# A hybrid attention/Fourier layer on eight cores: adaLN vectors summed on the vector engine, and four moves in the order of work

**Profiler page.** How to read it: one execution, slowest core, us unless ns; L and a number is a source line. 1 busy time by engine, 2 the same in 40 slices (tenths; PEclk the granted TensorE clock), 3 DMA queues, 4 the chain that set the end, 5 groups by cost and what they waited for, 6 DMA issues and landing times.

```text
span 1704.5 us, 27990 instructions; the slowest of 8 cores (1696.0 to 1704.5 us)
## 1 busy us (share of the span) xinstructions
PE 1571.7 (92%) x9252; PEld 784.1 (46%) x9252; DVE 721.5 (42%) x1138; ACT 566.8 (33%) x942; POOL 419.4 (25%) x238
## 2 busy tenths in 40 slices
PE   0179999999999999999999999999999999999996
PEld 0035344445766666444444444444444444444442
DVE  0057687775232222466133333333333333333236
ACT  1036155335888887005311111111111111111232
POOL 1001035432100010030404422443134422442130
PEclk9979999999999999999999999999999999999998
DMA  7999988647956698646344366354645365445704
GB/s 142 155 247 280 164 136 154 101 74 109 180 105 104 122 174 134 164 60 90 59 65 76 56 94 93 56 80 70 99 62 84 54 99 79 71 63 86 124 37 161
DMA packets 90685, 185.82 MB, mean 109 GB/s; under 512 B 3888, under 2 KB 63024, under 8 KB 86832
## 3 DMA queue, kind: packets, MB, share of 16 engines
q0 software_dynamic: 78640, 142.65, 54.1%
q1 hardware_dynamic: 11904, 41.39, 7.4%
HBM read 318.28 MB, written 8.39 MB: 192 GB/s over the span
## 4 chain that ended last, share of the span: by engine, by line
PE 75%; DMA 9%; DVE 9%; issue 3%; ACT 2%; POOL 1%; DVEq 0%; POOLq 0%; SPq 0%; ACTq 0%
PE psum L283 74%; DMA arena<-w_ada 5%; DVE arena L290 4%; DVE arena L641 2%; DMA arena<-qkg 2%; DMA arena<-x_own 1%; PE psum L287 1%; DMA arena<-w 1%; DVE arena L296 1%; POOL arena L290 1%; DVE arena L431 1%; ACT arena L643 0%; ACT arena L645 0%; ACT arena L428 0%; DVEq L127 0%
## 5 line engine op out<-in xcount | busy, mean ns | idle before, releaser
L283 PE MATMUL psum<-arena 128*128 128x512 bf16 (+5 forms) x8572 | 1539.1, 347 | 103.4 <-DMA arena<-w_ada 50.6
L283 PEld LDWEIGHTS psum<-arena 128*128 128x128 bf16 (+3 forms) x8572 | 743.7, 99 | 868.2 <-issue 158.6
L290 DVE TENSOR_TENSOR arena<-psum,arena 128x512 f32<-128x512 f32 (+2 forms) x602 | 408.9, 715 | 636.1 <-PE psum L283 594.0
L290 POOL TENSOR_TENSOR arena<-arena 128x2048 bf16<-128x2048 bf16 (+1 forms) x104 | 312.0, 3014 | 345.9 <-DMA arena<-w 243.2
L1086 ACT ACTIVATE arena<-psum 128x512 f32<-128x512 f32 x128 | 75.3, 588 | 660.7 <-PE psum L283 660.7
L844 ACT ACTIVATE arena<-psum 128x768 bf16<-128x768 f32 x288 | 226.4, 810 | 42.9 <-PE psum L283 35.6
L280 POOL DMA_DIRECT2D arena<-w_ada x48 | 35.1, 733 | 387.5 <-PE psum L283 341.4
L290 DVE TENSOR_TENSOR arena<-arena 128x256 f32<-128x256 f32 (+3 forms) x163 | 104.5, 641 | 28.4 <-ACT arena L1153 10.8
L391 ACT ACTIVATE arena<-arena 128x2048 bf16<-128x2048 f32 x26 | 49.6, 1909 | 181.5 <-DVE arena L290 99.0
L280 POOL DMA_DIRECT2D arena<-w x24 | 25.4, 1057 | 284.2 <-PE psum L283 255.2
L1088 ACT ACTIVATE arena<-arena 128x512 bf16<-128x512 f32 x128 | 80.6, 630 | 12.3 <-ACT arena L1086 0.7
(11 more groups left out here) (44 smaller groups left out, 261.6 us busy)
## 6 DMA issues: line engine op xcount, KB each, us to landing
arena<-w_ada POOLq DMA_DIRECT2D x48, 1024.0 KB, 14.0
arena<-w POOLq DMA_DIRECT2D x24, 2048.0 KB, 17.0
arena<-x_own SPq DMA_DIRECT2D x16, 1024.0 KB, 17.8
arena<-w_in POOLq DMA_DIRECT2D x7, 2048.0 KB, 20.1
arena<-w POOLq DMA_DIRECT2D x8, 1536.0 KB, 13.3
arena<-x_oth SPq DMA_DIRECT2D x8, 1024.0 KB, 13.0
out<-arena SPq DMA_DIRECT2D x16, 512.0 KB, 3.0
arena<-w_out POOLq DMA_DIRECT2D x3, 2048.0 KB, 18.8
```

The source lines that it names most:

```text
L283: S.add('pe', lambda e, o_=out, l=lhsT, r=rhs, a=start, b=stop, kw=kw: e.matmul(o_, lhsT=l, rhs=r, start=a, stop=b, **kw), reads=reads, wr ...
L290: S.add(eng, lambda e, o_=out, a=in0, b=in1, op=op: e.tensor_tensor(out=o_, in0=a, in1=b, op=op), reads=reads, writes=writes)
```

**Starting point.**

| | before |
|---|---|
| time, median of 3 (range) | 1705.59 us (1704.03 to 1711.31) |
| the profiled execution's own time / its span | 1706.0 us / 1704.5 us |
| spans of the cores | 1696.0 to 1704.5 us |
| busy over the span | PE 1571.7, DVE 721.5, ACT 566.8, POOL 419.4 us |
| 0 to 60 us | PE 3.8, DVE 3.4, ACT 7.4 us busy, 142 GB/s |
| 400 to 700 us (attention starts at 405, its last exp at 673.5) | PE 288.2, ACT 228.1, DVE 93.1 us busy |
| granted TensorE clock, 400 to 520 / 520 to 700 us | 0.99 / 1.00 |

**Computes.**

```python
mod_lat = silu(c) @ w_ada + b_ada          # (B, 6*2048): sh1, sc1, gt1, sh2, sc2, gt2 (m = 0..5)
h = rmsnorm(x, g1) * (1 + sc1) + sh1       # context: the same with its own vectors
q, k, v, u = split(h @ w_in)               # 1536 | 512 | 512 | 512
q, k = rope(rmsnorm(q, q_g)), rope(rmsnorm(k, k_g))      # context keys without rope
attn = softmax(q @ [kc; k]^T * 128**-0.5) @ [vc; v]      # 12 query heads, 4 kv heads
four = real(fft2(u, axes=(positions, group channels))) @ w_f     # 4 groups of 128
x = x + gt1 * (concat(attn, four) @ w_out)
h2 = rmsnorm(x, g2) * (1 + sc2) + sh2
x = x + gt2 * (relu(h2 @ w1)**2 @ w2)
out = rmsnorm(x, final_g)
```

**Change tried.**

- The sign change of the rope gains (a small DVE operation that needs the `qkg` transfer) moves from ahead of all other DVE work to behind the fourth tile of the v projection.
- The modulations m = 2, 3, 5 are no longer matmuls of a 32-column stationary. DVE multiplies 128 rows of `w_ada` by their column of silu(c) and adds them to a 128x2048 float32 accumulator, in two halves of 1024; 16 such pairs give a modulation. TensorE then sums over the partitions: by a matmul with a matrix of ones, four of 512 columns, for m = 2 and 5, and by 16 matmuls with two columns of ones for m = 3. The bias is one row, loaded into a zeroed accumulator and fetched some steps ahead, where it was a full 128-row tile.
- Flips use bank 7 and no longer exclude the open Fourier groups; they come one step later in a unit, and the last flip stands behind the first tile of the output projection.
- The first eight Fourier fillers (the folded weights) are emitted between the first and the second scores; the others start at step 10 instead of 36 and leave a step free behind each closed group.

```diff
@@ -229,6 +229,7 @@
         stat = AV(o, 1408); o += 1408
         fcol = AV(o, 72); o += 72
         dcol = AV(o, 64); o += 64
+        SF = AV(o, 64); o += 64
         assert o <= 6.5 * KB
         base = 6.5 * KB
         WB = [AV(base, 16 * KB, BF16), AV(base + 16 * KB, 16 * KB, BF16)]
@@ -323,10 +324,10 @@
             x_load(t)
         dma('sp', qkg, qkg_d[:, :, :], 'c_qkg', writes=['qkg'])
         swn = qkg.rearrange("p (b c) (a f d) -> p b c a f d", b=2, a=2, f=2)[:, :, 1, :, 0, :]
-        S.add('dve', lambda e: e.tensor_scalar(out=swn, in0=swn, scalar1=-1.0, scalar2=None, op0=ALU.mult), writes=['qkg'])
         S.add('dve', lambda e: e.memset(STP, 0.0), writes=['sT'])
         S.add('act', lambda e: e.activation(out=STP[:, :, 0:2], in_=ccol_t.rearrange("p (k r) -> p k r", r=2), func=AF.Silu),
               reads=['ccol'], writes=['sT'])
+        S.add('act', lambda e: e.activation(out=SF, in_=ccol_t.rearrange("p (k r) -> p k r", r=2)[:, :, 0], func=AF.Silu), reads=['ccol'], writes=['sF'])
         S.add('dve', lambda e: e.memset(V1[:, :, :, 128:129], 1.0), writes=['V%d' % c for c in range(18)])
 
         def load_ada(m, p, slots, tag, after=()):
@@ -474,6 +475,8 @@
 
         for t in range(NT):
             vbank[t] = project(t, 4)
+            if t == 3:
+                S.add('dve', lambda e: e.tensor_scalar(out=swn, in0=swn, scalar1=-1.0, scalar2=None, op0=ALU.mult), writes=['qkg'])
             if t + 2 < NT:
                 x_flip_pe(t + 2)
                 x_flip_ev(t + 2)
@@ -766,14 +769,14 @@
         ON = [AV(o_, 768, BF16) for o_ in (G(7, 1536), G(8, 1536))]
         ABT = [AV(G(10 + i), 2 * KB, BF16).rearrange("p (a n) -> p a n", a=2) for i in range(2)]
         wcs = AV(G(12), 2 * KB, BF16).rearrange("p (g d) -> p g d", g=8)
-        MODROW2 = AV(G(13), 2 * KB)
+        ONESF = AV(G(13), 512)
         ALT = AV(G(14), 2 * KB, BF16)[0:1, :]
         ACC = [AV(P0, 8 * KB), AV(P0 + 8 * KB, 8 * KB)] + [AV(QT0 + t * 8 * KB, 8 * KB) for t in range(6)]
         E0 = QT0 + 48 * KB
         assert E0 + 12 * KB <= P0
         GT1 = AV(T0 + 4 * KB, 8 * KB)
         GT2 = AV(T0 + 12 * KB, 8 * KB)
-        for k in (['mixT_%d' % t for t in range(8)] + ['on0', 'on1', 'wcs', 'alt']
+        for k in (['mixT_%d' % t for t in range(8)] + ['on0', 'on1', 'wcs', 'alt', 'onesf']
                   + ['pt%d' % i for i in range(4)] + ['abt%d_%d' % (i, j) for i in range(2) for j in range(2)]):
             S.alias(k, ALLH)
         S.alias('modrow', ALLH)
@@ -791,9 +794,52 @@
         GH = NQH // NKV
         TBANK = 6
 
+        def ada_cols(m, p0, acc):
+            hk = ['gt%dh%d' % (m, h) for h in range(2)]
+            if m != 3:
+                for k in hk:
+                    S.alias(k, ['gt%d' % m])
+                S.add('dve', lambda e: e.memset(acc, 0.0), writes=['gt%d' % m])
+                dma('sp', acc[0:1, :], bgate_d[0:1, 0 if m == 2 else 1, :], 'gt%d' % m, writes=['gt%d' % m])
+                for _ in range(4):
+                    yield
+            for kc in range(16):
+                pi, a = p0 + kc // 2, kc % 2
+                i = pi % 4
+                for h in range(2):
+                    hs = slice(h * 1024, (h + 1) * 1024)
+                    rk = ['adb%d' % i, 'sF'] + (['gt%d' % m] if m != 3 else [])
+                    if m == 3 and kc == 0:
+                        S.add('dve', lambda e, hs=hs, i=i, a=a, kc=kc: e.tensor_scalar(out=acc[:, hs], in0=ADA2[i][:, a, hs], scalar1=SF[:, kc:kc + 1], scalar2=None, op0=ALU.mult),
+                              reads=rk, writes=[hk[h]])
+                    else:
+                        S.add('dve', lambda e, hs=hs, i=i, a=a, kc=kc: e.scalar_tensor_tensor(out=acc[:, hs], in0=ADA2[i][:, a, hs], scalar=SF[:, kc:kc + 1], in1=acc[:, hs],
+                                                                                              op0=ALU.mult, op1=ALU.add), reads=rk, writes=[hk[h]])
+                    if h == 0 and a == 0 and kc > 0:
+                        refill()
+                    yield
+            refill()
+            if m == 3:
+                for q in range(4):
+                    for i in range(4):
+                        kc = q * 4 + i
+                        mm(PS(7)[:, kc * 2:kc * 2 + 2], acc[:, kc * 128:(kc + 1) * 128], ONESF[:, 0:2], True, True, [hk[kc // 8], 'onesf'], ['ps7'])
+                tt('dve', modcol[:, m], PS(7)[:, 0:32].rearrange("p (j r) -> p j r", r=2), bcol[:, m].unsqueeze(2).to_broadcast([128, 16, 2]), ALU.add,
+                   ['ps7', 'bcol'], ['modcol%d' % m])
+                yield
+                S.alias('gt5', hk)
+            else:
+                for jb in range(4):
+                    js = slice(jb * 512, (jb + 1) * 512)
+                    mm(PS(7), ONESF, acc[:, js], True, True, [hk[jb // 2], 'onesf'], ['ps7'])
+                    copy('dve', acc[:, js], PS(7), ['ps7'], ['gt%d_%d' % (m, jb)])
+                    yield
+
+        S.add('dve', lambda e: e.memset(ONESF, 1.0), writes=['onesf'])
+
         def ada_rest():
-            for m in ADAORD:
-                yield from ada_gen(m, ADA2, 'adb', 7, MODROW2, SELR, {2: GT1, 5: GT2}.get(m), refill)
+            for n, m in enumerate(ADAORD):
+                yield from ada_cols(m, n * 8, GT1 if m == 2 else GT2)
 
         def fourier():
             tb = 'ps%d' % TBANK
@@ -870,10 +916,10 @@
         def flip_O(ui):
             qt, kh = units[ui]
             for g in range(GH):
-                tr(PSB(TBANK)[:, g * 128:(g + 1) * 128], ON[ui % 2][:, g * 128:(g + 1) * 128], ident,
-                   reads=['on%d' % (ui % 2), 'ident'], writes=['ps%d' % TBANK])
+                tr(PSB(7)[:, g * 128:(g + 1) * 128], ON[ui % 2][:, g * 128:(g + 1) * 128], ident,
+                   reads=['on%d' % (ui % 2), 'ident'], writes=['ps%d' % 7])
             copy('dve', mixT[:, kh * GH:(kh + 1) * GH, qt * 128:(qt + 1) * 128],
-                 PSB(TBANK)[:, 0:GH * 128].rearrange("p (g n) -> p g n", g=GH), ['ps%d' % TBANK], ['mixT_%d' % qt])
+                 PSB(7)[:, 0:GH * 128].rearrange("p (g n) -> p g n", g=GH), ['ps%d' % 7], ['mixT_%d' % qt])
 
         g_ada, g_four = ada_rest(), fourier()
         def prefetch_wo():
@@ -890,8 +936,11 @@
         flips = []
         four_st = [None]
         hold = [0]
-        NADA = 73
+        NADA = 114
         emit_S(0)
+        for _ in range(8):
+            four_st[0] = next(g_four)
+        assert four_st[0] is None
         emit_S(1)
         for k, (ui, pr) in enumerate(steps):
             if k + 2 < len(steps):
@@ -902,28 +951,25 @@
                 qk_back(NQK - 3 + (k - 4) // 2)
             if k in (2, 5):
                 v_bias(k // 4)
-            if k == 28:
-                for kk in ['gt2', 'gt5'] + ['gt%d_%d' % (m, j) for m in (2, 5) for j in range(4)]:
+            if k == 10:
+                for kk in ['gt2', 'gt3h0', 'gt3h1', 'gt5'] + ['gt%d_%d' % (m, j) for m in (2, 5) for j in range(4)]:
                     S.alias(kk, late)
-                dma('sp', GT1, bgate_d[:, 0, :], 'gt2', reads=['on0'], writes=['gt2'])
-            if k == 100:
-                dma('sp', GT2, bgate_d[:, 1, :], 'gt5', reads=['on0'], writes=['gt5'])
-            if pr == 2 and ui > 0:
+            if pr == 3 and ui > 0:
                 flips.append(ui - 1)
-            if k >= 16 and (k - 15) * NADA // (len(steps) - 16) > (k - 16) * NADA // (len(steps) - 16):
+            if k >= 12 and (k - 11) * NADA // (len(steps) - 14) > (k - 12) * NADA // (len(steps) - 14):
                 next(g_ada, None)
-            elif flips and four_st[0] != 'open':
+            if flips:
                 flip_O(flips.pop(0))
-                hold[0] = 1
             elif hold[0]:
                 hold[0] = 0
-            elif four_st[0] != 'end' and k >= 36:
+            elif four_st[0] != 'end' and k >= 10:
                 four_st[0] = next(g_four, 'end')
+                if four_st[0] is None:
+                    hold[0] = 1
                 if four_st[0] == 'end':
                     prefetch_wo()
             if pr == NPAIR - 1:
                 norm_O(ui)
-        flip_O(len(units) - 1)
         assert four_st[0] == 'end' and not flips
         for _ in g_ada:
             pass
@@ -1033,6 +1079,8 @@
                 for mc in range(16):
                     mm(PS(bank), mixT[:, mc, t * 128:(t + 1) * 128], wsl[mc][0], mc == 0, mc == 15,
                        ['mixT_%d' % t, wsl[mc][1]], ['ps%d' % bank])
+                if cb == 0 and t == 0:
+                    flip_O(len(units) - 1)
                 tm = tm_i[0] % 4
                 tm_i[0] += 1
                 ca = slice(cb * 512, (cb + 1) * 512)
@@ -1048,7 +1096,7 @@
                         for i in range(4, 8):
                             norm2_x(i, n2[i])
             if cb == 0:
-                OLDH = (['pt%d' % i for i in range(4)] + ['on0', 'on1', 'wcs', 'alt', 'selr', 'ft', 'wof0', 'wof1', 'modrow', 'ccm', 'scm', 'wfm']
```

(5 more changed lines are left out.)

**Forecast.** After the start, transfers bind up to about 127 us; in attention TensorE sets the pace, with ScalarE close behind. The terms 7 + 14 - 3 + 1 = 19 us off 1705.6 give 1686 us, range 1674 to 1698 us.

**Outcome.** New time over old: 0.996, so close to no change.

The changed kernel took 1702.16 us (median of 20) against 1707.26 us for the kernel before, a difference of 5 us. By the ratio, 0.996 (95% interval 0.9951 to 0.997), it is 0.4% faster, inside the half per cent that counts as no change, where 1686 us was forecast. Medians are over all executions, and ratios leave out the few in which the cores of a die ran at a lower clock. The profiled execution took 1703.75 us, its span 1702.2 us.

What follows compares the result with a forecast made beforehand.

Steps and rivals of the forecast that it cites:

- The expected gain in attention: Attention, paced by TensorE: 14 us from modulation matmuls removed, less 3 us for late DVE evictions.
- move work without removing it: nothing: Fourier weights emitted earlier, between the first scores: claimed to give 0 us.
- 3 us for evictions that a busier DVE would do late: Attention: DVE's evictions for flips and Fourier come later, some in TensorE's way, costing 3 us.
- The 16 column sums: Modulation m = 3: 16 small float32 matmuls stand in for 4; 24 more weight loads cost about 5 us.
- The start: Kernel start: DVE's first instruction no longer waits for the rope gains, so the hole in the transfers closes, 7 us off.
- The matmuls taken away: Attention: 192 narrow modulation matmuls, 19.2 us of TensorE, go; 14 us left after about 5 us for added weight loads.
- the price of the sums: DVE in attention: 96 operations of 1024 elements at an estimated 1.22 us each, 117 us.
- DVE as the brake: Attention: sums exceed 1.22 us, DVE sets the pace and holds PSUM banks; 15 us longer, 1714 us; chance of slower 0.04.
- The last flip: Output projection: the last flip placed behind one of its tiles gives 1 us.

Runs made afterwards that it cites:

- the kernel made to tell: Kernel before plus later sign change, dft_alt first, eight Fourier fillers between first scores, last flip behind a projection tile, no sums on DVE: 1701.6 us, ratio 0.9981.

**Why the prediction was wrong.**

**Main cause.** The forecast was 19 us less, and 0.4% came (5 us by the medians, 7 by the ratio). The expected gain in attention was real, and it was given back in three holes: stretches of attention in which TensorE stood still or worked at half its clock. Two were opened by the change's own reordering, the third by the form of one of the new sums. With the three mended and everything else left, the kernel took 1677.2 us, ratio 0.9837 against 0.996, and attention took 252.3 us instead of 273.9 (268.4 before).

- At 418 us TensorE waited 10.4 us for a 2 KB row of constants, queued behind 4 MB of `w_ada` and now needed 26 steps earlier. Moving the row to the front alone gave 12.8 us.
- At 570 us DVE waited 8.6 us for a piece of `w_ada`, and TensorE 6.6 us for DVE. The prefetch of `w_out` and x had been issued at 536.6 us into the `w_ada` stream instead of at 617.0 us behind it. Moving it back alone gave 10.1 us.
- At 589 us sixteen two-column float32 matmuls stood in one place between two steps; ScalarE waited 4.4 us and the clock fell. Spreading them over four places alone gave 6.3 us, of which a part is a shorter wait for `w_ada`.

Together they gave 21 us by the ratios and 25 by the medians. Some 3 to 4 us of each gain lie ahead of attention and are not explained by the edits, so the prices of the single holes are rough. What attention shows by itself, 21.6 us, is not touched by that.

**The step that failed** is the sentence that the earlier Fourier weights "move work without removing it: nothing". Beside 3 us for evictions that a busier DVE would do late, it is all that the forecast says of the moved Fourier work, and nothing in it asks when that work starts and ends. Work that moves takes its data needs and its transfers along. The Fourier part started at step 10, before its last operand had landed, and ended at step 136 instead of 225, because a modulation filler no longer takes a Fourier filler's place (`elif` became `if`). The prefetch hangs on that end. A kernel that had only the small moves and kept the modulations on TensorE showed the second hole too, with eight Fourier fillers moved: TensorE waited 8.7 us for `w_ada`, and the kernel took 1701.6 us where 1695.8 had been reached without those moves. The 16 column sums were priced by TensorE's time for their weight loads alone (5 us; they were busy for 4.4), and the fall of the clock behind them was not counted.

**The start** was the right mechanism and too small: 7 us forecast, 10.9 us measured with the sign change alone (0.9936), all of it kept to the end. Transfers stood still for two slices of 3 us, but moved only 80 to 149 GB/s in the four behind them, where the changed kernel moved 161 to 176. Over the six slices that is 1.5 MB less, which at the changed kernel's rate there (166 GB/s) is an estimated 9 us. The forecast counted the hole and not its edge.

**The matmuls taken away and the price of the sums** were about right. One sum of 1024 took 1.275 us where 1.22 was forecast (the row that the forecast names, 692 ns for 512, gives 1.38 when doubled; how it came to 1.22 it doesn't say). DVE was busy for 200 us of 300. The forecast's own terms, 117 on top of 93, are 210 of 300 or 70%, and not the "about 80%" it states. With the holes mended attention took 16.4 us less than with the sign change alone, where 11 (14 less 3) were forecast. How much of the 16.4 belongs to the sums, and how much to the flips' own bank and the other moves, stays open: the kernel made to tell opened a hole of its own. So without the holes the forecast of 1686 us would have been some 9 us too high, still inside its range.

**DVE as the brake**, the rival named in the forecast (attention 15 us longer, 1714 us), is refuted as a cause. With the same sums on DVE and the holes mended, attention took 252.3 us, and TensorE's waits for DVE in it came to 5.6 us, nearly all ahead of the first steps, where the kernel before had waited 3.5 us for DVE too. In the second hole DVE was the link by which a late transfer reached TensorE.

**The last flip** behind a projection tile: from the last exp to the end, as means of the eight cores, 1026.5 us after and 1029.9 before, against 1 us forecast. Of the other kernels, four with the flip behind the tile took 1026.3 to 1027.7 us and the one without it (the sign change alone) 1030.4; the kernel with all three holes mended took 1029.5, with two cores some 7 and 13 us longer than the rest. So about 3 us came, but no run moved the flip alone, and how much is the flip's is not shown.

**The clock** made each hole dearer. The granted clock was at 1.00, the 2.4 GHz level, when TensorE stopped at 418 us, and at 0.50 (1.2 GHz) from 422 to 434 us, with TensorE at work in the last six of these microseconds. Behind the column sums, at 594 to 598 us, the exps of 0.81 us followed one another at 1.29 us. The Trainium skill, "TensorE: Matmul & The Clock Gate", section "What's actually happening", has these two levels and says that activity releases the throttle; the holes at 418 and 570 us, where TensorE stood still first, agree. The one at 589 us is less plain by that page: the profile shows TensorE busy for 2.00 of 2.00 us at 590 to 592 us, with two-column matmuls and their weight loads, while the clock fell to 0.86 and then 0.50. In the kernel with only the prefetch moved it fell again there (0.98 and 0.85 in two slices of 10 us), with no stall ahead. Why it falls there is not shown.

**What to carry to other kernels.**

When work moves, list what it reads and what is triggered by its end, and find both in the transfers' queue: a 10 us stall here came from a row of 2 KB behind 4 MB, another from a prefetch that came 80 us too early. A stream with a deadline (here one piece of `w_ada` per 7 us, 4 slots deep) is not to be joined by 4 MB without one; tie a prefetch to the end of that stream and not to the end of whatever frees its buffer. Where a diff turns an `elif` into an `if`, count through the loop when each stream now ends. At the start of a kernel, look for the first instruction of each engine that waits for a transfer which nobody needs yet: moving one such instruction gave 10.9 us here, more than the whole change.

**What the hardware showed that was not expected.**

- A transfer that was issued behind four others on the same queue took 24.6 us to land; the same transfer issued first took 3.3, 2.0 and 1.9 us in three kernels. `w_ada` pieces rose from a median of 9.9 us in attention to 29.2 us behind `w_out`, although the x tiles went out on another engine's queue. The Trainium skill, "DMA: Bandwidth & Descriptors", section "Issuing engines are not separate DMA queues", says that transfers of any engine run on the same 16 DMA engines and interleave; the DMA share of 1.01 to 1.11 in the slices from 540 to 600 us, with both queues' transfers in it, agrees.
- The clock fell to half under a train of 32 float32 matmul passes with two columns (4.4 us busy), though no idle time of TensorE is on record there, and was back (0.94) only from 598 us on, after some 5 us of ordinary attention work. With the other holes mended and the passes spread over four places between the steps, the clock stayed at 1.00. With the wait for `w_ada` right ahead of them it was at 0.50 from 572 to 584 us, through the first three, and at 0.59 in the two microseconds of the fourth.
